# Strassen's seven products in the gate units of a two-block kernel, between the tiles of its attention

## The edit

Each gate unit (1024 x 512) and the rows (256 x 1024) are cut into 2 x 2 blocks, and the unit's output is formed by seven products of half the inner dimension, 256 features and 128 tokens. Banks 0 and 1 hold four regions of 256 columns: A, the fifth product, B and C. VectorE forms four row sums once and four weight sums per unit, and two cross sums per unit (one of them, C, stays in its bank, the other, D, goes to `gate`); ScalarE holds the first product (copied into B) and the fifth (copied to `gate_fifth`), and copies A, C and B out. In the first tile of a unit TensorE does products 1 and 5, then 2 and 6; in the second 7 and 3, then 4. The row sums, two weight sums of the first unit and the crossed weights of the last two are formed before the first tile's `scale_probs`, those of the first two units in the pairs before. `gate_rows` of the spatial gating moves from tiles 2 and 3 to tiles 3 and 5, and three sums of the output projection's weights from tiles 4 to 6 to behind the tiles.

```diff
@@ -178,7 +178,36 @@
 
     return B1_OUTS + 2 + len(PAIR_PRODUCTS) * p + PAIR_PRODUCTS.index(i) + 1
 PAIRS_AT = 2 * NH
-FF_AT = PAIRS_AT + 2 * PAIRS
+GATES_AT = PAIRS_AT + 2 * PAIRS
+GATES = 4
+GATE_PRODUCTS = (1, 5, 2, 6, 7, 3, 4)
+GATE_OUT = "ACB"
+
...
@@ -231,7 +260,7 @@
     if n < 11:
         return "projected", paired((n - 1) // 2, 4) if n else B1_OUTS + 2
     if n < 15:
-        return "projected", paired(PAIRS - 1, 4) + 4 * (n - 10)
+        return "projected", gated(n - 11, 4)
     if n < 17:
         return ("projected_a", 2) if n == 15 else ("projected_b", 2 * KC)
     if n < 19:
...
+
+        gate_rowsums = extra[:, 0:2048].rearrange("p (i k t) -> p i k t", i=4, k=4)
+        gate_t1, gate_t2 = (extra[:, 2048 + 1024 * q:3072 + 1024 * q].rearrange("p (k n) -> p k n", k=4) for q in range(2))
+        GATE_AT = {"A": (0, 0), "fifth": (0, 2 * P), "B": (1, 0), "C": (1, 2 * P)}
+
+        def gate_block(name):
+
+            b, lo = GATE_AT[name]
+            return bank[b][:, lo:lo + 2 * P]
+
+        def gate_weights(u):
+
+            w = w3(B2_SLOTS[(11 + u) % RING], KC)
+            return w[:, 0:4, 0:256], w[:, 0:4, 256:512], w[:, 4:8, 0:256], w[:, 4:8, 256:512]
+
+        def gate_columns(u, name):
+
+            c, lo = 4 * u + 2 * (name in "CD"), P * (name in "BD")
+            return gate[:, c:c + 2, lo:lo + P]
 
         rtmp = scw[:, 1024:1536].rearrange("p (k n) -> p k n", k=4)
 
@@ -1297,22 +1346,57 @@
                                   ident[:, :])
                     last.then_inc(S("qk_turned"), 1)
 
-            n_feat = [0]
-            gate_slot = [0]
-
-            def gate_chunk():
-
-                n = n_feat[0]
-                if n % 4 == 0:
-                    gate_slot[0] = take2(11 + n // 4)
-                pe.wait_ge(S("evac"), n_out[0] - (1 if n >= 2 else 0))
-                b = bank[n % 2]
-                for k in range(KC):
-                    last = mm(b[:, 0:T], w3(gate_slot[0], KC)[:, k, (n % 4) * P:(n % 4 + 1) * P], hn2[:, k, :],
-                              start=(k == 0), stop=(k == KC - 1))
+            def gate_product(i, u, lhs, rhs, name, start):
+
+                o = gate_block(name)
+                for q in range(2):
+                    for k in range(4):
+                        last = mm(o[:, q * P:(q + 1) * P], lhs[:, k, q * P:(q + 1) * P], rhs[:, k, :],
+                                  start=(start and q == 0 and k == 0), stop=(k == 3), skip_group_check=True)
                 last.then_inc(S("projected"), 1)
-                n_feat[0] += 1
-                n_out[0] += 1
+
+            def gate_summed(key):
+                pe.wait_ge(S("halves_summed"), GATE_SUMS[key])
+
+            def gate1(u):
+                take2(11 + u)
+                if u == 0:
+                    pe.wait_ge(S("evac"), n_out[0] - 1)
+                else:
+                    pe.wait_ge(S("evac"), gate_left(u - 1, "A"))
+                gate_product(1, u, gate_weights(u)[0], hn2[:, 0:4, 0:P], "A", True)
+
+            def gate5(u):
+                gate_summed(("rows", 1))
+                gate_summed((1, u))
+                gate_product(5, u, gate_t1, gate_rowsums[:, 0], "fifth", False)
+
+            def gate2(u):
+                pe.wait_ge(S("held"), GATES_AT + 2 * u + 2)
+                gate_product(2, u, gate_weights(u)[2], hn2[:, 4:8, 0:P], "A", False)
+
+            def gate6(u):
+                pe.wait_ge(S("held"), GATES_AT + 2 * u + 1)
+                gate_summed(("rows", 2))
+                gate_summed((2, u))
+                gate_product(6, u, gate_t2, gate_rowsums[:, 1], "B", False)
+
+            def gate7(u):
+                pe.wait_ge(S("crossed"), GATES_AT + 2 * u + 1)
+                gate_summed(("rows", 3))
+                gate_summed(("cross", u))
+                gate_product(7, u, gate_weights(u)[1], gate_rowsums[:, 2], "B", False)
+
+            def gate3(u):
+                pe.wait_ge(S("crossed"), GATES_AT + 2 * u + 1)
+                gate_summed(("rows", 4))
+                gate_product(3, u, gate_weights(u)[3], gate_rowsums[:, 3], "C", False)
+
+            def gate4(u):
+                pe.wait_ge(S("crossed"), GATES_AT + 2 * u + 2)
+                pe.wait_ge(S("evac"), gate_left(u, "C"))
+                gate_summed((4, u))
+                gate_product(4, u, gate_weights(u)[2], hn2[:, 4:8, P:T], "B", False)
 
             def scores(n):
 
@@ -1386,9 +1470,15 @@
 
             for n in range(AH):
                 j, tile = n // 2, n % 2
-                gate_chunk()
+                if tile == 0:
+                    gate1(j)
+                    gate5(j)
+                else:
+                    gate7(j)
+                    gate3(j)
                 pe.wait_ge(S("probs_scaled"), n + 1)
                 if n == 0:
+                    pe.wait_ge(S("evac"), n_out[0])
                     pe.wait_ge(S("ws_ready"), 2)
                 if n >= 1:
                     pe.wait_ge(S("PT_ready"), 2 * n)
@@ -1398,7 +1488,11 @@
                 last.then_inc(S("probs_turned"), 1)
                 if n + 1 < AH:
                     scores(n + 1)
-                gate_chunk()
+                if tile == 0:
+                    gate2(j)
+                    gate6(j)
+                else:
+                    gate4(j)
                 pe.wait_ge(S("PT_ready"), 2 * n + 2)
                 blocks = [(g, first // P + i) for g, first, keys in key_blocks(tile) for i in range(keys // P)]
                 for b, (g, kt) in enumerate(blocks):
@@ -1416,7 +1510,8 @@
                     last = mm(bank[4 + t][:, g * HD:(g + 1) * HD], wsT[:, g, :],
                               uv[:, t, 512 + g * HD:512 + (g + 1) * HD], start=True, stop=True)
                 last.then_inc(S("mixed"), 1)
-            pe.wait_ge(S("evac"), n_out[0])
+            pe.wait_ge(S("evac"), gate_left(GATES - 1, "B"))
+            pe.wait_ge(S("crossed"), GATES_AT + 2 * GATES)
             for q, (src, lo) in enumerate(((aT, 0), (sT, 4))):
                 if q == 1:
                     pe.wait_ge(S("sgu_rows"), 2)
@@ -1949,11 +2044,20 @@
             act.dma_start(lngb[:, 512:1024], A["sgu_ln_b_2"].partition_broadcast(P).rearrange("p a b -> p (a b)")).then_inc(S("ln_loaded"), 16)
             pair(4)
 
-            def gate_evac():
-                c = n_out[0] - GATE0
-                evac(gate[:, c, :], ACT.Copy, n=T, b=c % 2, at=paired(PAIRS - 1, 4) + c + 1)
-
-            GATE0 = n_out[0]
+            def gate_hold(u):
+
+                act.wait_ge(S("projected"), gated(u, 5))
+                act.wait_ge(S("evac"), gate_left(u - 1, "B"))
+                A_(gate_block("B"), gate_block("A"), ACT.Copy).then_inc(S("held"), 1)
+                A_(gate_fifth, gate_block("fifth"), ACT.Copy).then_inc(S("held"), 1)
+
+            def gate_evac(u, name):
+
+                act.wait_ge(S("projected"), gated(u, {"A": 2, "C": 3, "B": 4}[name]))
+                if name == "C":
+                    act.wait_ge(S("crossed"), GATES_AT + 2 * u + 2)
+                A_(gate_columns(u, name), gate_block(name).rearrange("p (c t) -> p c t", c=2), ACT.Copy) \
+                    .then_inc(S("evac"), 1)
 
             def exp_scores(n):
                 c = 100 + 8 * (n % 2)
@@ -1966,19 +2070,23 @@
             exp_scores(0)
             for n in range(AH):
                 j, tile = n // 2, n % 2
-                gate_evac()
+                if tile == 0:
+                    gate_hold(j)
+                else:
+                    gate_evac(j, "C")
                 act.wait_ge(S("probs_turned"), n + 1)
                 if n >= 1:
                     act.wait_ge(S("pv"), n)
                 A_(PTb[:, 0:512], bank[2][:, :], ACT.Copy).then_inc(S("PT_ready"), 1)
+                gate_evac(j, "AB"[tile])
                 if n + 1 < AH:
                     exp_scores(n + 1)
-                gate_evac()
                 act.wait_ge(S("pv"), n + 1)
                 A_(by_class(aT[:, j, :], tile), bank[4 + 2 * (n % 2)][:, 0:P].rearrange("p (c j a) -> p c j a", c=2, j=4),
                    ACT.Copy).then_inc(S("attn_cols"), 1)
 
-            act.wait_ge(S("evac"), n_out[0])
+            act.wait_ge(S("evac"), gate_left(GATES - 1, "B"))
+            act.wait_ge(S("crossed"), GATES_AT + 2 * GATES)
             for q in range(2):
                 A_(gate[:, KC * q:KC * q + KC, :], gate[:, KC * q:KC * q + KC, :], ACT.Sigmoid) \
                     .then_inc(S("evac"), 1)
@@ -2760,6 +2868,51 @@
                     last = v.tensor_tensor(x2, c, d, ALU.add)
                 last.then_inc(S("roped"), 1)
 
+            def gate_sum(i, u):
+
+                b11, b12, b21, b22 = gate_weights(u)
+                if i == "cross":
+                    dve.wait_ge(S(f"landed{B2_SLOTS[(11 + u) % RING]}"), LANDED2[11 + u])
+                    ins = v.tensor_tensor(b12, b22, b12, ALU.subtract)
+                elif i == 2:
+                    dve.wait_ge(S("halves_summed"), GATE_SUMS["cross", u])
```

(87 more changed lines are left out.)

## What the kernel has to compute

```python
def second_block(x, positions, norm1_g, w_in, sgu_ln_g, ...):
    h = rmsnorm_2(x, norm1_g[l])
    proj = h @ w_in[l]
    qkv = proj[..., :QKV_COLS].reshape(B, S, 3, N_DIL, ATTN_HEADS_PER_GROUP, HEAD_DIM)
    uv = proj[..., QKV_COLS:QKV_COLS + 2 * SGU_WIDTH]
    gate_a = jax.nn.sigmoid(proj[..., QKV_COLS + 2 * SGU_WIDTH:QKV_COLS + 2 * SGU_WIDTH + D_MODEL])
    gate_b = jax.nn.sigmoid(proj[..., QKV_COLS + 2 * SGU_WIDTH + D_MODEL:])
    ...
    attn = jnp.sum(alpha[..., None].astype(x.dtype) * jnp.stack(outs, axis=0), axis=0)
    attn = attn.reshape(B, S, ATTN_WIDTH)
    sgu = spatial_gating(uv, sgu_ln_g[l], sgu_ln_b[l], w_spatial[l], b_spatial[l])
    merged = gate_a * (attn @ w_proj_attn[l]) + gate_b * (sgu @ w_proj_sgu[l])
    x = x + merged @ w_out[l]
    h2 = rmsnorm_2(x, norm2_g[l])
    ff = jax.nn.silu(h2 @ w_ffn_gate[l]) * (h2 @ w_ffn_up[l])
    x = x + ff @ w_ffn_down[l]
```

## Where the time went without the edit

| | |
|---|---|
| time, median of 3 | 1203.94 us |
| span of the profiled execution | 1201.6 us |
| TensorE busy (PE) | 1029.7 us, 86% |
| weight loads (PEld, beside PE) | 679.8 us, 57% |
| VectorE busy (DVE) | 511.8 us, 43% |
| ScalarE busy (ACT) | 218.9 us, 18% |
| window 880 to 900 us: PE, DVE, ACT busy | 20.00, 12.51, 5.76 us |
| granted TensorE clock in that window | 1.00 |

### Profiler output for the unedited kernel

One profiled execution on the slowest core, in us unless ns is written; L12 is line 12 of the kernel. 1 busy time (PEld: TensorE's weight loads), 2 busy tenths in 40 slices (PEclk: granted clock), 3 DMA queues, 4 the chain that ended last, 5 costly groups with the idle time before them and its releaser, 6 DMA issues.

```text
span 1201.6 us, 14780 instructions
## 1 busy us (share of the span) xinstructions
PE 1029.7 (86%) x6310; PEld 679.8 (57%) x6310; DVE 511.8 (43%) x895; ACT 218.9 (18%) x454; POOL 17.2 (1%) x53
## 2 busy tenths in 40 slices
PE   8999999999747474737474699999999999999997
PEld 4999999854222222212121234444688859999743
DVE  6758846672110100000000047655465666656634
ACT  2535355011000000000000022221322102111001
POOL 1000000000000000000000010000000000000000
PEclk9999999999887887878887899999999999999999
DMA  9642338979999999999999995554332427554400
GB/s 342 210 163 77 126 141 297 348 300 396 428 428 428 427 427 428 428 428 428 429 429 426 413 387 215 196 188 175 141 140 71 140 70 228 175 176 145 172 1 35
DMA packets 88397, 318.49 MB, mean 265 GB/s; under 512 B 8837, under 2 KB 34553, under 8 KB 77577
## 3 DMA queue, kind: packets, MB, share of 16 engines
q1 hardware_dynamic: 80416, 314.58, 67.0%
q10 hardware_dynamic: 7912, 2.92, 1.0%
HBM read 316.44 MB, written 1.05 MB: 264 GB/s over the span
## 4 chain that ended last, share of the span: by engine, by line
PE 65%; DMA 30%; DVE 3%; ACT 1%; SPq 1%; issue 0%; POOL 0%; POOLq 0%; DVEq 0%; ACTq 0%
DMA arena<-in_w_up 27%; PE bank L849 11%; PE bank L1466 11%; PE bank L1337 9%; PE bank L1549 6%; PE bank L1122 5%; PE bank L1311 5%; PE bank L1051 4%; DMA ring<-in_w_in 3%; PE bank L1433 2%; PE bank L1025 2%; PE bank L925 1%; PE bank L1113 1%; PE bank L1014 1%; PE bank L828 1%; PE bank L1327 1%
## 5 line engine op out<-in xcount | busy, mean ns | idle before, releaser
L1122 PE MATMUL bank<-arena 128*32 128x512 f32 x336 | 126.1, 735 | 52.6 <-DMA arena<-in_w_up 52.6
L1122 PE MATMUL bank<-ring,arena 128*32 128x512 f32 x448 | 126.1, 727 | 0.0
L2560 DVE TENSOR_TENSOR h<-h,bank 128x512 f32<-128x512 f32 x8 | 5.5, 687 | 269.8 <-PE bank L1122 257.4
L1122 PE MATMUL bank<-extra,arena 128*32 128x512 f32 x112 | 60.4, 702 | 63.3 <-DMA arena<-in_w_gate 63.3
L1160 PE MATMUL bank<-arena 128*32 128x512 f32 x224 | 61.4, 710 | 37.0 <-DMA arena<-in_w_down 36.5
L1122 PEld LDWEIGHTS bank<-arena 128*32 128x32 f32 x336 | 31.6, 132 | 99.7 <-issue 99.7
L1337 PE MATMUL bank<-ring,arena 128*128 128x512 f32 x200 | 87.1, 593 | 0.0
L1466 PE MATMUL bank<-arena,ring 128*128 128x128 f32 x704 | 82.4, 275 | 0.0
L1466 PEld LDWEIGHTS bank<-arena,ring 128*128 128x128 f32 x704 | 80.5, 192 | 0.5 <-DVE arena L2083 0.2
L1122 PEld LDWEIGHTS bank<-extra,arena 128*32 128x32 f32 x112 | 13.7, 127 | 106.8 <-issue 106.8
L1337 PEld LDWEIGHTS bank<-ring,arena 128*128 128x128 f32 x200 | 37.6, 190 | 45.6 <-issue 45.4
(11 more groups left out here) (436 smaller groups left out, 1686.6 us busy)
## 6 DMA issues: line engine op xcount, KB each, us to landing
ring<-in_w_in SPq DMA_DIRECT2D x26, 2048.0 KB, 13.8
ring<-in_w_gate SPq DMA_DIRECT2D x16, 2048.0 KB, 40.4
arena<-in_w_up SPq DMA_DIRECT2D x16, 2048.0 KB, 35.1
ring<-in_w_up SPq DMA_DIRECT2D x16, 2048.0 KB, 39.6
ring<-in_w_down SPq DMA_DIRECT2D x16, 2048.0 KB, 39.8
arena<-in_w_down SPq DMA_DIRECT2D x15, 2048.0 KB, 35.6
extra<-in_w_gate SPq DMA_DIRECT2D x8, 2048.0 KB, 34.7
arena<-in_w_gate SPq DMA_DIRECT2D x8, 2048.0 KB, 48.0
```

The costliest lines, as they stand in the source:

```text
L1122: last = mm(bank[b][e * CAP:(e + 1) * CAP, :], main.xgT[:, k, e * CAP:(e + 1) * CAP], w[e][:, k, :], start=(k == 0), stop=(k == KC - 1))
```

## Timing with the edit

Run time went down by 0.5%.

The kernel with the change takes 1198.28 us, the median of 5 runs (1197.79 to 1199.66), against 1204.22 us before (1203.07 to 1207.36, 5 runs). The ratio is 0.995 with a 95% interval of 0.9937 to 0.9962, so 4.6 to 7.6 us are saved. The profiled execution's span went from 1201.6 to 1196.9 us.

What follows compares the result with a forecast made beforehand. The prediction took TensorE to set the pace in the attention's tiles. It summed 7.0 - 1.0 - 0.5 - 0.8 to about 5 us saved and forecast 1199 us, range 1195 to 1206.

Steps and rivals of the forecast that it cites:

- TensorE's time spared: Gate units: 256 matmuls of 128x256 (59.4 us) become 448 of 128x128 (52.4 us), 7.0 us less, in each pair's second tile.
- hand-overs: Between groups of gate matmuls on TensorE: more hand-overs should take back about 1 us.
- 0.5 at the first tile: Before the first tile: VectorE's sums fill its 7.66 us gap, and the first transposes come about 0.5 us later.
- 0.8 in the tiles: In the attention's tiles: 0.8 us taken off the gain, the cross sum releasing product 7 costing perhaps 0.2 us per pair.
- the two outcomes that it held likeliest: Whole kernel: within 0.5% of before, chance 0.50, and faster by over 0.5%, chance 0.35.
- TensorE's 20.00 busy us of 20: Attention's tiles, 880 to 900 us: TensorE busy all 20.00 us, VectorE 12.51, so TensorE's spared work should come off the end.
- The eight sums: Before the first tile: four row sums of at most 0.69 us and four weight sums of 1.22 us make 7.6 us.
- The cross sum, priced at 0.2 us per pair: In the tiles: the cross sum releasing product 7 ends only about when TensorE gets there, perhaps 0.2 us per pair.
- the other side that the prediction named: In every tile: VectorE delivers probabilities or cross sums 1.2 us late, 10 us in eight tiles, giving 1208 us.
- The sums moved behind the tiles: Behind the tiles: three sums of 2.28 us delay the gating rows, but TensorE then has some 14 us of projection.

## Afterwards

### Why the prediction was right in its total and off in its terms

The prediction was 1199 us, 5 us less, by 7.0 us of TensorE's time spared, less 1.0 for hand-overs, 0.5 at the first tile and 0.8 in the tiles. The measured time is 1198.28 us, 5.9 us less (4.6 to 7.6 by the interval). The ratio of 0.995 (0.9937 to 0.9962) lies on the border of 0.5% between the two outcomes that it held likeliest, and does not decide between them.

**The main cause.** TensorE sets the pace through the attention's tiles, and the change spares it one of eight half-size products in each pair of tiles. A pair fell from 20.56 to 19.24 us, four pairs make 5.3 us, and the stretch from the last input pair to the output projection fell from 123.16 to 118.18 us, 4.98 us. With product 4 of each gate unit multiplied twice, and so eight products for eight, the stretch was 125.33 us and the kernel took 1205.81 us against 1203.90 before: the gain was gone.

**What set the pace, rightly said.** The prediction took TensorE's 20.00 busy us of 20 as the sign that its work comes off the end. With one of the eight inner steps left out of the kernel before, nothing else changed, the stretch fell by 6.47 us: the work spared there does come off.

**The spared time, over-sized.** The prediction divided busy time by count: 232 ns for a matmul of 128x256, 117 ns for one of 128x128, half the time for half the columns, hence 59.4 - 52.4 = 7.0 us. The busy time of a group ends with the tail of its last matmul, under which the next group already runs, and there were many short groups. From start to start, a pair's four chunks of before are 3.65 + 3.56 + 3.65 + 3.56 = 14.42 us, 57.7 us in four pairs where the prediction had 59.4; seven products are 13.1 us, 52.4 us in four pairs, as it had them. So four pairs spare 5.3 us, not 7.0.

Half the columns cost 52% of the time, not half. With one of eight inner steps left out of before, a pair fell from 20.56 to 18.83 us, 216 ns for each of the 8 matmuls spared; with product 4 doubled, a pair rose from 19.24 to 21.02 us, 111 ns for each of the 16 added (in the trace one follows another after 112). Over the 112 matmuls of a pair's seven products the 3 to 4 ns above half of 216 make the 0.4 us by which a pair of the change (19.24 us) is longer than one with seven full-width steps (18.83 us), 1.6 us in four pairs.

The Trainium skill ("TensorE: Matmul & The Clock Gate", Back-to-back issue gap) has the gap of an isolated matmul as its columns over the clock plus a fixed part, and warns that at few columns this counts too little, for want of the weight loads. The trace of these float32 matmuls agrees with the warning, not with one fixed part: 112 ns for 128 columns and 216 ns for 256 leave 8 ns (2 x 112 - 216) that do not shrink, 216 ns and 429 ns for 512 columns only 3 ns, and the 32 matmuls of 64 columns in the spatial gating still take 930.72 - 927.10 = 3.62 us, 113 ns each. What holds the narrow ones near 112 ns stays open.

**The hand-overs, priced at 1.0 us, cost 0.3.** The gate work of a pair stands in four unbroken runs before and after, since products 1 and 5, 2 and 6, 7 and 3 follow each other without a pause. The start of a run costs some 0.1 us in both kernels: with the change product 1's 16 matmuls, which open one, take 871.59 - 869.70 = 1.89 us and product 5's, behind them, 873.38 - 871.59 = 1.79; in before 16 of 216 ns are 3.46 us and a chunk takes 874.43 - 870.87 = 3.56. So only the last tile pays, as told below.

**The first tile, priced at 0.5 us, cost nothing.** The eight sums were sized well (7.2 us, from 845.19 to 852.34), and they ended 0.60 us before ScalarE's exponentials did. The first transposes hang on those exponentials: they came 11.77 us behind the start of the last input pair's product 3 before, with the change, and with seven inner steps in the kernel before, and 11.78 us with VectorE's row and weight sums cut to one column. For the same reason no saving of TensorE's ahead of the first tile could come through: it began its gate work earlier and waited 1.07 us for the probabilities instead of 0.17.

**The cross sum, priced at 0.2 us per pair, cost nothing but came close.** The sum that releases product 7 ended at 860.53 in the first pair, and product 7 began at 860.98, with no idle time before it. With the row and weight sums ahead of it cut to one column the stretch stayed at 118.19 us. With one more weight sum of 128x1024 in front of it the wait appeared at once, 0.67 us in each of four pairs, and the stretch grew by 2.97 us: the margin was some 0.40 us. So the other side that the prediction named, VectorE late by one weight sum in every tile, did not happen, but one more such sum per pair gives back more than half of the gain.

**The sums moved behind the tiles cost nothing, as forecast.** The three sums of the output projection's weights run from 924.05 to 930.74, and what VectorE does behind them is done 2.26 us before TensorE's transposes at the end of the first projection give it its next input. The wait ahead of the second projection is 0.94 us in both kernels.

**What was not foreseen.** The last tile has no next scores between its transposes and its gate work. The program lets the last product begin only when ScalarE has copied block C out of its bank; that copy ends at 923.47, and the product begins at 923.57 (the profile names no releaser for it). That is 923.57 - 922.37 = 1.20 us behind the start of the transposes, where the last chunk of before came 926.69 - 925.81 = 0.88 us behind. So 0.3 us are lost: 5.3 less 0.3 is the 5.0 of the stretch. That the prediction came to 5 us as well was luck, the work of two errors of about the same size: a gain too large by 1.7 us, and costs of 2.3 us of which 0.3 were there.

What stays open is the difference between the stretch (5.0 us) and the medians (5.9 us). It lies inside the interval of the measurement; against the median of 27 later runs of the kernel before, 1203.90 us, the change saves 5.6 us, and the two profiled executions differ by 4.7 us in all. No run here shows more time saved outside the stretch.

### What to carry to other kernels

Price a replaced group of matmuls by the time from start to start in the timeline, not by busy time over count, and take the narrower matmul at its own pace (112 ns for 128 columns where 256 took 216): here seven eighths of the multiplications cost 91% of the time (13.1 of 14.42 us). To see whether new work on another engine is hidden, look at the one wait it can delay and the time left ahead of it, here 0.40 us in a pair of 19.24 us, not at that engine's idle share. A saving ahead of a wait that another engine ends does not reach the end.

### What the runs showed of the hardware

VectorE's weight sums read and write the weight ring while TensorE loads weights from it (849.99 to 852.34 us beside product 1 at 849.28), and did not slow it: with the row and weight sums cut to one column the stretch differed by 0.01 us.

At a granted clock of 1.00, equal float32 matmuls of 128 rows, each with a weight load of its own, follow one another after 429 ns for 512 columns, 216 for 256, 112 for 128 and 112 for 64 (each of them half of a float32 matmul of the program). Halving 512 columns nearly halves the time, halving 256 leaves 52%, and below 128 nothing was won.
